# Decoder trunk layer on eight cores: ordered loads, single pooling steps, output adds on GpSimd, modulation weights as row blocks

### What does this kernel compute?

```python
mod = silu(c) @ w_ada + b_ada                       # 1024 -> shift, scale, gate of 1024 each
h = rmsnorm(x, norm_gain) * (1 + scale) + shift
a, ga, u, v, gb, ma, mb = split(h @ w_in)           # 512, 512, 512, 512, 512, 1024, 1024
# mixer A: 4 groups of 128 channels, trailing mean over 2, 4, 8, 16 positions minus the token
ya = ((pooled(a) @ pool_w + pool_b) * pool_scale) * silu(ga)
# mixer B: chunks of 128 positions, lower-triangular W per group
yb = (gelu(u) * (W @ layernorm(gelu(v)) + sgu_b)) * silu(gb)
merged = sigmoid(ma) * (ya @ w_branch_a) + sigmoid(mb) * (yb @ w_branch_b)
x = x + gate * (merged @ w_out)
y = rmsnorm(x, final_gain)                          # plus the new pooling state and the last v rows
```

### What was edited?

- Loads: the x tiles 4 to 7 are issued when the weights of a are in, tiles 8 to 11 when those of v are, tiles 12 to 15 when tile 11 is in. Before, tile 4 waited for the last shift weights and the others for nothing.
- The modulation weights for scale and shift come as four blocks of 4 x 128 rows by 1024 columns, in place of four blocks of 1024 rows by 512 columns. The matmuls of the modulation wait for both blocks.
- Pooling is cut into 28 single steps; one follows each piece of u, one each last piece of a group of gb, and the last four follow pieces of ga. The shifted adds are scalar_tensor_tensor in place of tensor_tensor. The sgu of group g stands ahead of the pieces of gb of that group.
- Both residual adds of a tile are on GpSimd; the root comes one stage later there. The final matmuls of a tile wait for the merged columns that they read.
- The mean is folded into the scale of ScalarE's Square.

```diff
-    w_from = {"scale0": w_ada_v[:, :, D:D + 512], "scale1": w_ada_v[:, :, D + 512:2 * D],
-              "shift0": w_ada_v[:, :, 0:512], "shift1": w_ada_v[:, :, 512:D],
+    w_from = {"scale0": w_ada_v[:, 0:4, D:2 * D], "scale1": w_ada_v[:, 4:8, D:2 * D],
+              "shift0": w_ada_v[:, 0:4, 0:D], "shift1": w_ada_v[:, 4:8, 0:D],
...
+    pool_order = [(g, half) for g in range(4) for half in (1, 0)]
+    steps = [("pool", g, half, i) for g, half in pool_order for i in range(g + 2)]
     for g in range(4):
         for p in range(5):
-            order += [("u", g, p)]
-            if g > 0 and p < 4:
-                order += [("sgu", g - 1, p)]
-            if g > 1 and p == 4:
-                order += [("pool", g - 2, 1), ("pool", g - 2, 0)]
+            order += [("u", g, p)] + steps[:1]
+            steps = steps[1:]
     order += [("W", "ma1"), ("sgu", "s")]
     for g in range(4):
         for p in range(5):
-            order += [("gb", g, p)]
-            if g == 0 and p < 4:
-                order += [("sgu", 3, p)]
-            if g in (1, 2) and p == 0:
-                order += [("pool", g + 1, 1), ("pool", g + 1, 0)]
+            order += ([("sgu", g, p)] if p < 4 else steps[:1]) + [("gb", g, p)]
+            steps = steps[1:] if p == 4 else steps
...
     for g in range(4):
         for p in range(5):
-            order += [("ga", g, p)]
+            order += [("ga", g, p)] + steps[:1]
+            steps = steps[1:]
...
-                pe.wait_ge(s("merged"), at("merged", (7, 4)))
+                pe.wait_ge(s("merged"), at("merged", (7, next(p for p in range(5) if columns(t).stop <= PIECES[p][1]))))
...
+        def add(out, x, y):
+            return e.scalar_tensor_tensor(out, x, 1.0, y, ALU.mult, ALU.add)
...
-                e.tensor_tensor(dst[:, 0:L + 1024 - c0], new, old, ALU.add).then_inc(s("p_step"), up("p_step", (g, half, i)))
+                add(dst[:, 0:L + 1024 - c0], new, old).then_inc(s("p_step"), up("p_step", (g, half, i)))
...
-                e.tensor_tensor(ug[:, g, c0:c0 + 512], ug[:, g, c0:c0 + 512], s_mid[n % 2][:, :, :].rearrange("p i t -> p (i t)"), ALU.mult).then_inc(
-                    s("us"), up("us", (g, b)))
+                e.scalar_tensor_tensor(ug[:, g, c0:c0 + 512], ug[:, g, c0:c0 + 512], 1.0, s_mid[n % 2][:, :, :].rearrange("p i t -> p (i t)"),
+                                       ALU.mult, ALU.mult).then_inc(s("us"), up("us", (g, b)))
...
-                dve.wait_ge(s("gated"), at("gated", (t, 1)))
-                e.tensor_tensor(x_out[t][0:P, 512:D], x_out[t][0:P, 512:D], gt[0:P, :], ALU.add).then_inc(s("x_new1"), up("x_new1", t))
...
-                P, gt = rows[t], gated[(2 * outs.index(t)) % 4]
-                pool.wait_ge(s("gated"), at("gated", (t, 0)))
-                e.tensor_tensor(x_out[t][0:P, 0:512], x_out[t][0:P, 0:512], gt[0:P, :], ALU.add).then_inc(s("x_new0"), up("x_new0", t))
+                P, n = rows[t], outs.index(t)
+                for hh in range(2):
+                    half = slice(hh * 512, (hh + 1) * 512)
+                    pool.wait_ge(s("gated"), at("gated", (t, hh)))
+                    e.tensor_tensor(x_out[t][0:P, half], x_out[t][0:P, half], gated[(2 * n + hh) % 4][0:P, :], ALU.add).then_inc(
+                        s("x_new"), up("x_new", (t, hh)))
+
+            elif stage == "fin":
+                t = at_[0]
                 pool.wait_ge(s("yy"), at("yy", t))
-                root(t, ss2[0:P, t:t + 1], ms2[0:P, t:t + 1], r2[0:P, t:t + 1], "r2", P, 1.0 / D)
+                root(r2[0:rows[t], t:t + 1], ss2[0:rows[t], t:t + 1], "r2", t)
...
-                if t == 4:
-                    sp.wait_ge(s("d_shift1"), 16)
+                if t in (4, 8, 12):
+                    behind = {4: "d_a", 8: "d_v", 12: "d_x11"}[t]
+                    sp.wait_ge(s(behind), 16)
```

More of the change, by code:

```diff
@@ L153, in emit @@
             slot_of[name] = sb("w_" + name, [128, 2, 4, 512], BF16, at_)
+        elif name[:-1] in ("scale", "shift"):
+            slot_of[name] = sb("w_" + name, [128, 4, D], BF16, at_)
         else:
@@ L182, in emit @@
     negh = const("negh", [128, 1], F32)
-    ss, ms, rr, ve, rstd, ss2, ms2, r2 = [const(n, [128, 17], F32) for n in ("ss", "ms", "rr", "ve", "rstd", "ss2", "ms2", "r2")]
+    ss, rr, rstd, ss2, r2 = [const(n, [128, 17], F32) for n in ("ss", "rr", "rstd", "ss2", "r2")]
     mv = const("mv", [128, 17, 2], F32)
@@ L380, in pe_program @@
                 pe.wait_ge(s("silu_c"), at("silu_c", 0))
+                wait_weights(which + "0")
+                wait_weights(which + "1")
                 for n in range(8):
-                    name = f"{which}{n // 4}"
-                    wait_weights(name)
                     for k in range(8):
-                        ins = e.matmul(bk[:, n * NC_MOD:(n + 1) * NC_MOD], slot_of[name][:, k, (n % 4) * 128:(n % 4 + 1) * 128],
+                        ins = e.matmul(bk[:, n * NC_MOD:(n + 1) * NC_MOD], slot_of[f"{which}{k // 4}"][:, k % 4, n * 128:(n + 1) * 128],
                                        cT[:, k, 0:NC_MOD], start=k == 0, stop=k == 7)
@@ L448, in pe_program @@
                 pe.wait_ge(s("pooled"), at("pooled", (g, 0)))
+                pe.wait_ge(s("pooled"), at("pooled", (g, 1)))
                 e.matmul(bk[:, 0:c1 - c0], pool_w_bf[:, g, :], apool[:, g, c0:c1], start=True, stop=True).then_inc(
@@ L515, in act_program @@
                     out = xn_s
-                e.activation(out[0:P, :], x_in[t][0:P, :], AF.Square, accum_out=ss[0:P, t:t + 1]).then_inc(s("xx"), up("xx", t))
+                e.activation(out[0:P, :], x_in[t][0:P, :], AF.Square, scale=D ** -0.5, accum_out=ss[0:P, t:t + 1]).then_inc(s("xx"), up("xx", t))
             elif stage == "E" and at_[0] != "s":
@@ L583, in act_program @@
                 P = rows[t]
-                act.wait_ge(s("x_new0"), at("x_new0", t))
-                act.wait_ge(s("x_new1"), at("x_new1", t))
+                act.wait_ge(s("x_new"), at("x_new", (t, 1)))
                 if t != 8:
                     act.wait_ge(s("yy"), at("yy", outs[outs.index(t) - 1]))
-                e.activation(jk[0:P, :], x_out[t][0:P, :], AF.Square, accum_out=ss2[0:P, t:t + 1]).then_inc(s("yy"), up("yy", t))
+                e.activation(jk[0:P, :], x_out[t][0:P, :], AF.Square, scale=D ** -0.5, accum_out=ss2[0:P, t:t + 1]).then_inc(s("yy"), up("yy", t))
     def dve_program(e):
@@ L595, in full, with pool_step @@
             return bank_of[key]
-        def pool_half(g, half):
+        def add(out, x, y):
+            return e.scalar_tensor_tensor(out, x, 1.0, y, ALU.mult, ALU.add)
+        def pool_step(g, half, i):
             w, L = WINDOWS[g], NS + half * 1024
-            steps = g + 1
-            src, n = apool[:, g, :], 0
-            for i in range(steps):
+            base = L - (w - (2 << (i - 1))) if i else 0
+            if i:
+                dve.wait_ge(s("p_step"), at("p_step", (g, half, i - 1)))
+            if i <= g:
                 far = 1 << i
-                c0 = L - (w - 2 * far)
-                dst = pt[i % 2]
+                c0, dst = L - (w - 2 * far), pt[i % 2]
                 if i == 0:
-                    if (g, half) != (0, 1):
-                        dve.wait_ge(s("pooled"), at("pooled", (g, "high") if half == 0 else (g - 1, 0)))
+                    if (g, half) != pool_order[0]:
+                        before = pool_order[pool_order.index((g, half)) - 1]
+                        dve.wait_ge(s("pooled"), at("pooled", before))
                     new, old = apool[:, g, c0:L + 1024], apool[:, g, c0 - 1:L + 1023]
                 else:
-                    dve.wait_ge(s("p_step"), at("p_step", (g, half, i - 1)))
+                    src = pt[(i - 1) % 2]
                     new, old = src[:, c0 - base:L + 1024 - base], src[:, c0 - far - base:L + 1024 - far - base]
-                e.tensor_tensor(dst[:, 0:L + 1024 - c0], new, old, ALU.add).then_inc(s("p_step"), up("p_step", (g, half, i)))
-                src, base = dst, c0
-            dve.wait_ge(s("p_step"), at("p_step", (g, half, steps - 1)))
+                add(dst[:, 0:L + 1024 - c0], new, old).then_inc(s("p_step"), up("p_step", (g, half, i)))
+                return
+            src = pt[g % 2]
             if half == 0:
@@ L619, in pool_half @@
                 dve.wait_ge(s("p_first"), at("p_first", g))
-            e.scalar_tensor_tensor(apool[:, g, L:L + 1024], apool[:, g, L:L + 1024], -float(w), src[:, 0:1024], ALU.mult, ALU.add).then_inc(
-                s("pooled"), up("pooled", (g, "high" if half else "low")))
+            ins = e.scalar_tensor_tensor(apool[:, g, L:L + 1024], apool[:, g, L:L + 1024], -float(w), src[:, 0:1024], ALU.mult, ALU.add)
             if half == 0:
                 dve.wait_ge(s("psum"), at("psum", 0))
-                e.scalar_tensor_tensor(apool[:, g, 0:NS], aT[:, g, 0:NS], 1.0 - w, psumT[:, g, :], ALU.mult, ALU.add).then_inc(
-                    s("pooled"), up("pooled", (g, 0)))
```

(28 more changed lines are left out.)

### What did one profiled run look like?

One profiled execution on the slowest core, in us unless ns is written; L12 is line 12 of the kernel. 1 busy time (PEld: TensorE's weight loads), 2 busy tenths in 40 slices (PEclk: granted clock), 3 DMA queues, 4 the chain that ended last, 5 costly groups with the idle time before them and its releaser, 6 DMA issues.

```text
span 510.4 us, 7264 instructions; the slowest of 8 cores (506.7 to 510.4 us)
## 1 busy us (share of the span) xinstructions
PE 415.8 (81%) x2402; PEld 223.7 (44%) x2402; DVE 250.8 (49%) x359; ACT 146.3 (29%) x274; POOL 151.1 (30%) x205
## 2 busy tenths in 40 slices
PE   1211686959999949939999999999999998999940
PEld 1211333435466525515555555555555554444420
DVE  1102125654467999993432222222223232799996
ACT  3202563634323413212332222222221211222221
POOL 4200314343240038920012222222421212444442
PEclk9999869889999979978999999999999999999995
DMA  8999999907579006050004200000990002943233
GB/s 200 167 156 212 195 229 200 195 9 90 69 100 167 11 1 84 0 82 1 3 0 57 37 1 0 1 2 1 111 139 0 1 0 39 301 202 123 94 136 148
DMA packets 27990, 45.49 MB, mean 89 GB/s; under 512 B 1464, under 2 KB 21424, under 8 KB 27937
## 3 DMA queue, kind: packets, MB, share of 16 engines
q0 software_dynamic: 19792, 19.92, 29.7%
q1 hardware_dynamic: 8161, 25.10, 15.8%
HBM read 56.13 MB, written 9.27 MB: 128 GB/s over the span
## 4 chain that ended last, share of the span: by engine, by line
PE 63%; DVE 13%; DMA 12%; issue 6%; POOL 3%; ACT 1%; SPq 1%; DVEq 0%; POOLq 0%; ACTq 0%
PE pbk L351 34%; PE pbk L491 12%; DMA w_v<-w_in 10%; PE pbk L462 5%; DVE pt L613 5%; PE pbk L467 5%; PE pbk L402 4%; DMA xins<-xs 2%; DVE s_mid L726 1%; DVE st L685 1%; DVE xlo L785 1%; POOL rr L795 1%; DVE apool L620 1%; POOL rstd L795 1%; DVE gated L777 1%
## 5 line engine op out<-in xcount | busy, mean ns | idle before, releaser
L836 POOL TENSOR_TENSOR mergedT<-sma,smb 128x412 bf16<-128x412 bf16 (+1 forms) x40 | 38.6, 965 | 168.2 <-DVE smb L753 168.2
L750 DVE TENSOR_TENSOR sma<-pbk,sma 128x412 bf16<-128x412 f32 (+1 forms) x40 | 23.5, 588 | 115.5 <-PE pbk L462 115.5
L491 PE MATMUL pbk<-w_out,mergedT 128*128 128x512 bf16 (+1 forms) x272 | 60.8, 387 | 2.2 <-POOL mergedT L836 2.2
L351 PE MATMUL pbk<-hT,w_ma 128*128 128x412 bf16 (+1 forms) x320 | 62.4, 338 | 0.0
L351 PE MATMUL pbk<-hT,w_mb 128*128 128x412 bf16 (+1 forms) x320 | 62.4, 338 | 0.0
L578 ACT ACTIVATE sma<-pbk 128x412 bf16<-128x412 f32 (+1 forms) x40 | 20.6, 515 | 96.2 <-PE pbk L351 96.2
L491 PEld LDWEIGHTS pbk<-w_out,mergedT 128*128 128x128 bf16 (+1 forms) x272 | 26.7, 99 | 36.2 <-issue 5.7
L351 PEld LDWEIGHTS pbk<-hT,w_ma 128*128 128x128 bf16 x320 | 31.0, 98 | 25.5 <-issue 1.2
L351 PEld LDWEIGHTS pbk<-hT,w_mb 128*128 128x128 bf16 x320 | 31.2, 98 | 24.7
L828 POOL TENSOR_TENSOR ug<-ug,sgb 128x412 bf16<-128x412 bf16 (+1 forms) x20 | 28.4, 1446 | 42.7 <-DVE ug L720 41.0
L351 PE MATMUL pbk<-hT,w_a 128*128 128x412 bf16 (+1 forms) x160 | 29.9, 348 | 9.3 <-DMA w_a<-w_in 9.3
(11 more groups left out here) (127 smaller groups left out, 546.1 us busy)
## 6 DMA issues: line engine op xcount, KB each, us to landing
xin<-xp SPq DMA_DIRECT2D x8, 512.0 KB, 9.7
xhi<-xp SPq DMA_DIRECT2D x8, 512.0 KB, 25.7
xlo<-xp SPq DMA_DIRECT2D x8, 512.0 KB, 11.7
yp<-xhi SPq DMA_DIRECT2D x8, 512.0 KB, 2.7
yp<-xlo SPq DMA_DIRECT2D x8, 512.0 KB, 2.6
w_scale<-w_ada POOLq DMA_DIRECT2D x2, 1024.0 KB, 20.1
w_shift<-w_ada POOLq DMA_DIRECT2D x2, 1024.0 KB, 31.4
w_ma<-w_in POOLq DMA_DIRECT2D x2, 1024.0 KB, 17.2
```

The source lines that it names most:

```text
L351: ins = e.matmul(bk[:, 0:c1 - c0], w[:, k, j * 128:(j + 1) * 128], hT[:, k, c0:c1], start=k == 0, stop=k == 7)
L491: ins = e.matmul(bk[0:P, :], mergedT[:, k, columns(t)], slot_of[f"out{hh}"][:, k, :], start=k == 0, stop=k == 7)
L750: e.tensor_tensor(sma[n % 3][:, 0:w], bk[:, 0:w], sma[n % 3][:, 0:w], ALU.mult).then_inc(s("t1"), up("t1", (i, p)))
L836: e.tensor_tensor(mergedT[:, i, c0:c1], sma[n][:, 0:c1 - c0], smb[n][:, 0:c1 - c0], ALU.add).then_inc(s("merged"), up("merged", (i, p)))
```

### What were the times without the change?

| | |
|---|---|
| time, median of 3 | 512.04 us (511.33 to 566.0) |
| profiled execution's own time | 512.03 us |
| its span (slowest core) | 510.4 us |
| TensorE busy | 415.8 us (81%) |
| TensorE busy in 0 to 50, 50 to 80, 80 to 110 us | 8.4, 23.3, 21.2 us |
| granted clock there | 1.00, 0.77, 0.89 |
| TensorE busy in 480 to 510 us | 11.2 us |
| VectorE busy | 250.8 us (49%), 19.5 of 20 us from 460 to 480 us |
| ScalarE busy, GpSimd busy | 146.3 us, 151.1 us |
| one root on GpSimd in the output stage | 0.19 us and 0.55 us |

### Faster or slower?

Change in run time: +0.76%.

The changed kernel takes 515.21 us (median of 4, 514.84 to 515.94), the kernel before 511.68 us beside it: the ratio is 1.0076, with a 95% interval of 1.0055 to 1.0098. It is slower by three quarters of a per cent, where 484 us had been forecast. Executions in which the cores of one die ran disturbed, at a lower granted clock, are left out of every ratio, so a ratio need not be the quotient of two medians.

A forecast was written before the change was run, and what follows sets the result against it. TensorE was taken to be held up by loads at the head, pooling on VectorE in the middle and VectorE in the output stage: 512 - 6 - 15 - 9 = 482 us, stated as 484 us, range 472 to 498.

The forecast's parts named there:

- the output stage's 9 us of gain: Output stage: moving the second add from VectorE to GpSimd cuts 4.25 us a tile to about 3.6, saving 9 us.
- The way it named to no change: Held-back x tiles cost 8 us, GpSimd's adds exceed 1.6 us, output stage gains nothing: 510 us; chance within 2% 0.09.
- The head, 6 us: Head, bound by loads: holding x tiles back for the weights of a and v saves an estimated 6 us.
- The row blocks: Head: larger rows for the modulation weights were expected to save little.
- The middle, 15 us: Middle: single pooling steps beside the matmuls return 14 us of TensorE waits and perhaps 1 us of lower clock.
- two waits of TensorE behind the pooling, 7.7 and 6.4 us: Middle: TensorE waits for banks behind VectorE's whole pooling halves; single steps return both, 14 us.
- the 1 us allowed: Middle: perhaps 1 us returned from the lower clock after TensorE's pause.

### Why was the prediction wrong?

**The main cause.** The changed output stage takes 21.9 us longer (100.9 in place of 79.0 us, medians of the cores), because VectorE and GpSimd wait for each other in a ring. A tile needs, in this order, two gains on VectorE (products with the gate, 0.68 us each), two adds on GpSimd, a square sum on ScalarE, a root on GpSimd and a final product on VectorE. GpSimd's root of tile n-1, which the product of that tile needs, stands in its list behind the two adds of tile n; the adds wait for VectorE's gains of tile n; the product of tile n-1 waits for the root; and the next gains stand behind the product. One turn is 5.6 us (0.83 + 2.57 + 0.97 + 1.20 us from start to start in the one read in the trace), where VectorE, busy all the time, needed 4.13 us before. Three runs show it. The new output stage alone, put into the kernel before, made that kernel about 21 us slower (549.71 us, ratio 1.0394 with an interval of 1.0234 to 1.0554) and its stage 102.4 us long. The old output stage, put back into the changed kernel, brought it from 515.21 to 492.61 us. And with nothing but the final product placed one tile later, all work where it was, it took 496.87 us.

**The step that failed: the output stage's 9 us of gain.** The prediction added up each engine's work a tile, 3.6 us on GpSimd, 2.6 us on VectorE and 3.6 us on TensorE, and took the largest sum for the period, against 4.25 us before. The durations were right (adds of 1.26 us, root 0.19 + 0.55 us, product 1.28 us). The sum of an engine's work is a lower bound of the period, and it is reached only if no engine waits for the other's newest result. The diff shows that the root had moved behind the next tile's adds and that VectorE's order was unchanged; following one tile through both lists with the durations of the kernel before gives 0.68 + 2 x 1.27 + 0.19 + 0.55 + 1.27 = 5.2 us before any gaps, and 5.6 us were measured. So the stage lost 21.9 us where 9 us of gain had been counted.

**The way it named to no change was not the one.** It feared that the held-back x tiles would cost 8 us and that GpSimd's adds would slow down beside a busier VectorE, to over 1.6 us. Neither happened in the changed kernel: u started 3.8 us earlier, and the adds took 1.26 us, for in the ring the adds and the product never meet. The slowing is real, but it shows only once the ring is open: with the product one tile later the adds took 1.70 to 1.76 us in the mean, the product 1.95 to 2.21 us, and a tile 4.41 us. With that product on ScalarE instead, and without its multiplication by `final_gain`, the adds took 1.27 us again, a tile 3.45 us, and the stage 69.7 us in place of 83.1. So even with the ring foreseen and avoided, 3.6 us a tile would have been too low by the collision.

**The head, 6 us.** The gain was forecast too high, the direction right: v and u start 3.8 us earlier. The weights of v land at 56.5 us in place of 67.6, 11 us sooner, but then the chain of waits goes through the x tiles that were held back for them (start, us, what):

```profile
21.47 35.07 DMA w_v<-w_in
...
58.33 13.68 DMA xhi<-xp
72.07 20.36 DMA xhi<-xp
```

With the x tiles issued as before, the changed kernel took 516.74 us, 1.5 us more, and u started 1.0 us later, so the order of the loads is the smaller part of the 3.8 us. The row blocks were rightly taken as nearly free: with columns again it took 515.63 us. What gave most of the 3.8 us stays open.

**The middle, 15 us.** The amount came: from the start of u to the start of the merge the kernel before takes 111.2 us and the changed one 98.5, and the merge that follows 175.8 and 173.3 us: 12.7 + 2.5 = 15.2 us. The terms are not those of the prediction, so this is in part luck. It counted two waits of TensorE behind the pooling, 7.7 and 6.4 us, as gone. The 7.7 us is gone, and so are the matmuls at half clock behind it (in the kernel before, 0.68 and 0.81 were granted in 220 to 230 and 230 to 240 us, in the changed one 1.00): the ga stage takes 31.4 in place of 43.2 us. Of the 6.4 us only 1.4 came. VectorE's wait ahead of its first pooling step and TensorE's wait for the sample's gate:

```profile
DVE pt L597 <- DMA nvs<-vg: 5.0, 1, 5.0
PE pbk L350 <- DVE s_smp L718: 5.0, 1, 5.0
```

The first pooling step, which now comes early in the stretch of u, waits for the store of the last v rows, 3.7 to 5.8 us on the eight cores. From there VectorE works through the steps without another wait, and on each core TensorE waits for it as long as VectorE had waited for the store, within 0.1 us. So single steps did not bring this wait back, because the first of them came late; no run took the wait for the store away. Two things that the prediction did not count made up for it: the ga stage gave 11.8 us and not 7.7 (the wait was 9.1 us on four of the cores, and the half clock behind it was worth more than the 1 us allowed), and the wait of 2.2 us for the merged columns ahead of the output matmuls is gone, since they now wait only for the columns that they read. The steps of pooling also got shorter, from a median of 1.71 us (for the steps that read the earlier sum) to 1.23 us, because they no longer fall beside GpSimd's multiplications of gb: in the kernel before, too, the steps with GpSimd idle took 1.23 us.

So 3.8 us and 15.2 us came, 19.0 in all of the forecast 6 + 15 = 21, and the output stage took them back with 21.9 us.

### What carries over to other kernels?

The period of a stage in which two in-order engines feed each other is not the larger of their sums of work: walk one tile through both lists, and add up every instruction that must finish before the walk is back at its start. When part of a tile's work is put off on one engine, what consumes it on the other engine has to be put off by as much. Two engines of which each waits for the other in the table of waits (here 22.6 us for GpSimd's root and 17.1 us for VectorE's gains) are the sign of such a ring, and moving the consumer by one tile tests it without changing any work. A step that is moved to an earlier place brings its own waits along: the first pooling step met a store that had already landed where the step stood before.

### What did the runs show of the hardware?

A final product of 1,024 float32 elements a partition on VectorE, with two SBUF inputs, takes 1.28 us alone and 2.21 us when it starts 0.14 us behind a GpSimd add; the add that follows it is held up as well (two adds 3.47 us, not 2.48). It is a scalar_tensor_tensor, so this form is no way around the collision that the kernel before had with tensor_tensor: there VectorE's add of 512 elements took 0.69 us with GpSimd idle and 1.63 us when it started 0.18 us behind GpSimd's add. VectorE's gains, with one input in PSUM, took 0.68 to 0.69 us in all these kernels, beside GpSimd or not. A scaled copy of the same 1,024 elements on ScalarE took 1.13 us and left GpSimd's adds at 1.27 us.
